# Mixture-of-experts encoder: permuted slots with skipped pads, and expert weights in one transfer of 24 KB rows

**Profiler page.** How to read it: one execution, slowest core, us unless ns; L and a number is a source line. 1 busy time by engine, 2 the same in 40 slices (tenths; PEclk the granted TensorE clock), 3 DMA queues, 4 the chain that set the end, 5 groups by cost and what they waited for, 6 DMA issues and landing times.

```text
span 1887.1 us, 49501 instructions
## 1 busy us (share of the span) xinstructions
PE 1753.0 (93%) x19916; PEld 1188.1 (63%) x19917; DVE 630.7 (33%) x1320; ACT 245.8 (13%) x457; POOL 667.9 (35%) x800
## 2 busy tenths in 40 slices
PE   6999998999999999999939999899999999999991
PEld 4576556667767667677614455666777767677770
DVE  4634353322332223222142244433223222233214
ACT  0045120101111011011102112000011101110110
POOL 0200004445554555544320000444455544545532
PEclk9999999999999999999969999999999999999996
DMA  7440045999999999999941224389999999999983
GB/s 286 112 161 1 22 179 198 328 353 371 386 382 383 351 378 369 369 378 381 346 143 67 89 101 186 142 320 345 365 388 374 384 366 379 365 389 388 373 273 106
DMA packets 102808, 532.14 MB, mean 282 GB/s; under 512 B 19484, under 2 KB 21276, under 8 KB 52816
## 3 DMA queue, kind: packets, MB, share of 16 engines
q1 hardware_dynamic: 65808, 435.58, 57.7%
q0 software_dynamic: 31568, 81.34, 17.1%
q10 hardware_dynamic: 5360, 14.20, 2.1%
HBM read 492.15 MB, written 49.61 MB: 287 GB/s over the span
## 4 chain that ended last, share of the span: by engine, by line
DMA 41%; PE 41%; issue 9%; POOLq 4%; DVE 2%; POOL 1%; ACTq 0%; ACT 0%; DVEq 0%; SPq 0%
PE ps L542 39%; DMA sum<-work 38%; POOLq L1525 3%; DMA xperm<-tokens,work 3%; PE ps L802 1%; PE ps L557 1%; POOL xperm L1550 1%; DVE xres L1120 1%; POOLq L1531 1%; DMA lnp<-in_ln_in_b 0%; DVE work L1109 0%; DVE xres L1123 0%; POOL sum L1571 0%; POOL work L1545 0%; DMA xperm<-sum 0%
## 5 line engine op out<-in xcount | busy, mean ns | idle before, releaser
L542 PEld LDWEIGHTS ps<-work,ring 128*64 128x64 f32 x16384 | 697.2, 141 | 98.4 <-issue 83.4
L542 PE MATMUL ps<-work,ring 128*64 128x96 f32 x16384 | 721.0, 250 | 11.2 <-DVE work L1305 10.0
L542 PE MATMUL ps<-ring,work 128*96 128x512 f32 (+1 forms) x1152 | 526.3, 601 | 6.4 <-DVE work L1313 4.8
L1550 POOL DMA_INDIRECT xperm<-tokens,work x384 | 397.0, 1034 | 198.6 <-POOL work L1545 109.3
L1571 POOL DMA_INDIRECT sum<-work x128 | 188.7, 1474 | 483.5 <-issue 464.5
L542 PEld LDWEIGHTS ps<-ring,work 128*96 128x96 f32 (+1 forms) x1152 | 182.0, 166 | 262.3 <-issue 248.4
L1322 DVE TENSOR_TENSOR work<-work,ps 128x192 f32<-128x192 f32 x128 | 45.3, 354 | 606.0 <-PE ps L542 463.7
L1305 DVE STREAM_TRANSPOSE work<-xperm 128x768 f32<-128x768 f32 x128 | 125.0, 977 | 204.9 <-DMA xperm<-tokens,work 204.9
L965 ACT ACTIVATE work<-ps,work 96x512 f32<-96x512 f32 x128 | 87.5, 684 | 807.8 <-PE ps L542 770.2
L542 PE MATMUL ps<-ring,xT 128*128 128x512 f32 (+1 forms) x384 | 156.2, 565 | 0.3 <-DVE xT L1463 0.3
L1518 POOL DMA_DIRECT2D tokens<-xperm x8 | 4.4, 555 | 395.3 <-ACT xperm L926 395.3
(11 more groups left out here) (135 smaller groups left out, 705.9 us busy)
## 6 DMA issues: line engine op xcount, KB each, us to landing
ring<-in_exp_w_gate SPq DMA_DIRECT2D x128, 1024.0 KB
ring<-in_exp_w_up SPq DMA_DIRECT2D x128, 1024.0 KB
ring<-in_exp_w_down SPq DMA_DIRECT2D x128, 1024.0 KB
xperm<-tokens,work POOLq DMA_INDIRECT x384
ring<-in_o_w_in SPq DMA_DIRECT2D x8, 768.0 KB
sum<-work POOLq DMA_DIRECT2D x8, 512.0 KB, 9.7
tokens<-xperm POOLq DMA_DIRECT2D x8, 512.0 KB, 2.9
xperm<-sum ACTq DMA_DIRECT2D x8, 512.0 KB, 5.4
```

Source lines behind the costliest of these rows:

```text
L542: return nc.tensor.matmul(o, lhsT, rhs, start=first, stop=last)
L1550: pool.indirect_dma_start(out=xg[0:rows, u, k, :], out_offset=None, in_=xs[l].rearrange("t (a c) -> (t a) c", a=4), in_offset=bass.Indirec ...
```

**Old kernel.**

| what | value |
|---|---|
| time, median of 3 runs | 1890.52 us (1884.18 to 1891.2) |
| profiled execution, its own time | 1889.03 us |
| profiled execution, span | 1887.1 us |
| TensorE (PE) busy | 1753.0 us, 93% |
| weight loads of TensorE (PEld) busy | 1188.1 us |
| VectorE (DVE) busy | 630.7 us |
| GpSimd (POOL) busy | 667.9 us |
| ScalarE (ACT) busy | 245.8 us |
| moved by the DMA engines | 532.14 MB, 282 GB/s on average |
| queue q1 (SyncE's and ScalarE's transfers) | 65808 packets, 435.58 MB, 57.7% of the 16 engines' span |
| queue q0 (GpSimd's transfers) | 31568 packets, 81.34 MB, 17.1% |
| chain that ended last | DMA 41%, PE 41%, issue 9% |

**Reference program.**

```python
def moe_ffn(x, router_w, router_b, w_gate, w_up, w_down, sh_gate, sh_up, sh_down):
    ...
    _, eidx = lax.top_k(jnp.where(emask, sel, -jnp.inf), TOP_K)          # 8 of 64 experts per token
    ...
    def expert_block(args):
        toks, rw, e = args
        xb = x_pad[toks]
        hb = jax.nn.silu(xb @ w_gate[e]) * (xb @ w_up[e])                # 1024 -> 256, twice
        return (hb @ w_down[e]) * rw[:, None].astype(xb.dtype)           # 256 -> 1024
    ...
    routed = jax.ops.segment_sum(yb.reshape(P, D), row_tok, num_segments=T + 1)[:T]
    shared = (jax.nn.silu(xt @ sh_gate) * (xt @ sh_up)) @ sh_down
    return (routed + shared).reshape(B, S, D)
```

**Patch.** The slots are permuted: slot s takes the token of rank `s % 6 * 16 + s // 6`, so that an expert's real rows and its pads are spread evenly over the 96 slots. GpSimd reads no counts and does not branch: it always issues 128 partitions per gather and 96 rows per scatter, and the scatter's bound now lets it skip the pads, whose index lies past row 511. The host lays gate, up and down side by side in one array of 24 KB per partition, and SyncE loads an expert by one transfer whose rows are 24 KB.

```diff
+EXPERT_STEP = 16
 def full_value(item):
-    return PER_ITEM * (item // SLOTS + 1)
+    return sum(EXPERT_STEP if is_expert(k) else PER_ITEM for k in range(slot_of(item), item + 1, SLOTS))
...
             def load_expert(l, e, slot):
-                g, u, d = expert(slot)
-                for dst, name in ((g, "exp_w_gate"), (u, "exp_w_up")):
-                    sp.dma_start(dst, t[name][l, bass.ds(e, 1), :, :].rearrange("a (p j) f -> p (a j) f", j=NK))\
-                        .then_inc(slot_full[slot], 16)
-                sp.dma_start(d, t["exp_w_down"][l, bass.ds(e, 1), :, :].rearrange("a (p c) d -> p (a c) d", c=FC))\
+                sp.dma_start(ring[:, slot:slot + 1, :], t["exp_w"][l, bass.ds(e, 1), :, :].rearrange("a p c -> p a c"))\
                     .then_inc(slot_full[slot], 16)
...
-                def by_rows(n, steps, above, move):
-
-                    count = pool.value_load(cnt_tab[0:1, bass.ds(n, 1)], min_val=0, max_val=T)
-
-                    def choose(i):
-                        if i == len(above):
-                            move(steps[i])
-                            return
-                        with pool.If(count > above[i]):
-                            move(steps[i])
-                        with pool.Else():
-                            choose(i + 1)
-                        pool.nop()
-
-                    choose(0)
...
-                    for k in range(BLOCKS - 1):
-                        block_in(k, P)
-
-                    by_rows(n, (P, 32), (NB - 32,), lambda rows: block_in(BLOCKS - 1, rows))
+                    for k in range(BLOCKS):
+                        block_in(k)
...
-                    by_rows(n, ROW_STEPS, ROW_STEPS[1:], lambda rows: pool.indirect_dma_start(
-                        out=acc[l], out_offset=bass.IndirectOffsetOnAxis(ap=idx_cur[0:rows, u:u + 1], axis=0),
-                        in_=ysb[0:rows, b, :], in_offset=None, bounds_check=T + NB - 1, oob_is_err=True,
-                        compute_op=ALU.add).then_inc(scattered[b], 16))
+                    pool.indirect_dma_start(
+                        out=acc[l], out_offset=bass.IndirectOffsetOnAxis(ap=idx_cur[0:NB, u:u + 1], axis=0),
+                        in_=ysb[0:NB, b, :], in_offset=None, bounds_check=T - 1, oob_is_err=False,
+                        compute_op=ALU.add).then_inc(scattered[b], 16)
...
+def rank_of_slot():
+
+    return np.arange(NB) % (NB // 16) * 16 + np.arange(NB) // (NB // 16)
...
-    c[:, 704:704 + NB] = np.arange(NB)
+    c[:, 704:704 + NB] = rank_of_slot()
...
+    arrays["exp_w"] = np.concatenate([np.reshape(inputs[n], (DEPTH, E, P, 2 * D))
+                                      for n in ("exp_w_gate", "exp_w_up", "exp_w_down")], axis=-1)
```

More of the change, by code:

```diff
@@ L47 @@
 QUADS = E // 4
-ROW_STEPS = (NB, 80, 64)
 LEVELS = -(-T // NB)
@@ L64, in slot_of, with is_expert @@
     return item % SLOTS
+def is_expert(item):
+    return any(first <= item < first + E for first in IT_EXP)
 def full_value(item):
-    return PER_ITEM * (item // SLOTS + 1)
+    return sum(EXPERT_STEP if is_expert(k) else PER_ITEM for k in range(slot_of(item), item + 1, SLOTS))
 def build(nc, t, out):
@@ L321, in body @@
                 sp.nop()
-                for dst, name in ((of_gate, "exp_w_gate"), (of_up, "exp_w_up")):
-                    sp.dma_start(dst, t[name][l, bass.ds(e, 1), :, :].rearrange("a (p j) f -> p (a j) f", j=NK))\
-                        .then_inc(s["of_w"], 16)
-                sp.dma_start(of_down, t["exp_w_down"][l, bass.ds(e, 1), :, :].rearrange("a (p c) d -> p (a c) d", c=FC))\
-                    .then_inc(s["of_w"], 16)
+                w = t["exp_w"][l, bass.ds(e, 1), :, :].rearrange("a p (i c) -> p (a i) c", c=2 * D)
+                for i, dst in enumerate((of_gate, of_up, of_down)):
+                    sp.dma_start(dst.rearrange("p j f -> p (j f)").unsqueeze(1), w[:, i:i + 1, :]).then_inc(s["of_w"], 16)
                 sp.wait_ge(s["of_w"], q * 48 + 48)
@@ L681, in expert_step @@
                     slot = slot_of(IT_EXP[l] + u)
-                    pe.wait_ge(slot_full[slot], (n - u) * (PER_ITEM // SLOTS) + full_value(IT_EXP[l] + u))
+                    pe.wait_ge(slot_full[slot], (n - u) * (EXPERT_STEP // SLOTS) + full_value(IT_EXP[l] + u))
                     pe.wait_ge(xgT_done, n + (base + 1))
@@ L1547, in gather, with block_in @@
                     pool.sem_inc(pool_tick, 1)
-                    def block_in(k, rows):
+                    def block_in(k):
                         pool.indirect_dma_start(
-                            out=xg[0:rows, u, k, :], out_offset=None, in_=xs[l].rearrange("t (a c) -> (t a) c", a=4),
-                            in_offset=bass.IndirectOffsetOnAxis(ap=idx4_cur[0:rows, BLOCKS * u + k:BLOCKS * u + k + 1], axis=0),
+                            out=xg[:, u, k, :], out_offset=None, in_=xs[l].rearrange("t (a c) -> (t a) c", a=4),
+                            in_offset=bass.IndirectOffsetOnAxis(ap=idx4_cur[:, BLOCKS * u + k:BLOCKS * u + k + 1], axis=0),
                             bounds_check=4 * T - 1, oob_is_err=False).then_inc(gathered[u], 16)
-                    for k in range(BLOCKS - 1):
-                        block_in(k, P)
-                    by_rows(n, (P, 32), (NB - 32,), lambda rows: block_in(BLOCKS - 1, rows))
+                    for k in range(BLOCKS):
+                        block_in(k)
                 def scatter(n, u, first):
@@ L1658 @@
         "o_v_ln_g", "o_v_ln_b", "o_w_spatial", "o_b_spatial", "o_w_out", "ln_mix_g", "ln_mix_b", "ln_ffn_g", "ln_ffn_b",
-        "router_w", "router_b", "exp_w_gate", "exp_w_up", "exp_w_down", "sh_w_gate", "sh_w_up", "sh_w_down"]
+        "router_w", "router_b", "sh_w_gate", "sh_w_up", "sh_w_down"]
 def kernel(**inputs):
```

**Estimate beforehand.** It took DMA to set the pace in the expert stages, TensorE close behind. Pads, larger rows and GpSimd's shorter loop summed to 0.42 us per expert, times 128 is 54 us: 1890.5 - 54 = 1836 us, range 1797 to 1874.

**Outcome.** Run time went up by 4.9%.

The changed kernel takes 1980.34 us (median of 4 runs, 1973.28 to 2004.07) against 1889.51 us: slower by 4.9%, ratio 1.0486 with a 95% interval of 1.0431 to 1.054. The profiled execution is the longest of the four, 2004.07 us with a span of 2001.7 us; it is read for where time goes, and the ratio is taken without it.

What follows compares the result with a forecast made beforehand.

Steps and rivals of the forecast that it cites:

- the price of longer packets: Expert loads on q1: larger weight rows cut packets from 24 to 8 per DMA engine and expert, guessed gain 0.1 to 0.3 us.
- DMA sets the pace: Expert stages: two large queues fill 78.7% and 23.3% of the engines' time, TensorE close behind; an expert starts every 10.08 us.
- The pads, put at 0.25 us per expert by their bytes: Scatters on q0: 588 KB per expert against 524 KB of real rows, some 15 rows go away, saving 0.25 us.
- the sum: Expert stages: gains total 0.35 to 0.55 us per expert, likeliest 0.42, times 128 is 54 us.
- the branches' removal: GpSimd ahead of each scatter: losing count loads and branches shortens the loop of scatters; no size given.
- TensorE's floor of 9.4 us per expert: Expert stages: TensorE without stalls needs 37.6 us for four experts; waiting is 0.68 us per expert, 87 us over 128.
- 1803 us from it: Whole kernel: the time, about 1803 us, if faster transfers gave full use of TensorE's slack.
- The rival: Expert stages: small packets wait behind longer ones; scatter landings over 10.5 us set a 10.6 us period, 1955 us; slower: 0.07.

**Why the prediction was wrong.**

The prediction was 1836 us, between 1797 and 1874, with 0.87 on faster; the kernel took 1980.34 us, 4.9% more than before. The main cause is the transfer of 24 KB rows: put alone into the kernel before, it made it 7.2% slower (2020.99 us against 1885.59 us, ratio 1.0723, 1.069 to 1.0755). With the slots alone and the loads in 8 KB rows the kernel took 1845.29 us (ratio 0.9784). The direction failed on one term, the price of longer packets.

**The step that failed: fewer, longer packets counted as a gain of 0.1 to 0.3 us per expert.** The throughput has next to nothing to give: three packets of 8 KB take 927 ns and one of 24 KB 914 ns. With 8 rows per engine and expert that is 8 x 13 ns, 0.1 us, the low end of the term. What the long row changes is how long others wait. By these times a gather's or scatter's packet that finds a load's packet ahead of it in its engine can wait up to 914 ns instead of 309, and it is one of several in its transfer; the wait of a single packet was not measured. Scatters landed after 8.0 us at the median (10.2 at most) before, after 9.2 us (11.9) with the 24 KB rows alone, and after 10.1 us (16.2) in the changed kernel, in the same stretch of 300 us. The Trainium skill, "DMA: Bandwidth & Descriptors", section "Queues, rings and completion order", says that an engine takes turns between its queues packet by packet; by that rule a longer packet on one queue delays each packet of another, and the landings agree. That it is the row and not the number of transfers is shown by one transfer per expert with 8 KB rows, 1848.92 us, and by rows of 16 and 8 KB, 1880.16 us, in between.

**How late landings became time.** Scatters don't overlap, so one starts when the one before has landed and GpSimd has come to the next issue. With the 24 KB rows alone a scatter started every 11.16 us instead of every 10.13 (350 to 650 us), while the time from a landing to the next issue stayed at 1.95 us at the median (half of the landings are on record), against 1.89 us. So there the loss is the longer landing in the chain of scatters: 1.03 us per expert times 128 is an estimate of 132 us, and 135 us were measured. In the changed kernel, without branches, that step is at most 1.0 us in 16 of 24 cases in the same stretch, and the chain sets the pace in these too. In the other 8 it is 2.1 to 7.4 us, and a second path counts, which goes through the gathers and TensorE.

The gathers are issued by GpSimd in one line with the scatters. At the median they landed no later, after 6.1 us in the changed kernel and 6.7 us with one transfer of 8 KB rows, but single ones took up to 13.8 us instead of 7.6; over the whole kernel VectorE waited 430.5 us for gathered rows, 204.9 us before. VectorE turns the rows of the expert after next, and only then compares tokens for the next index table. TensorE needs that table at the start of every group of four experts. Near 480 us VectorE waited for gathered rows, and TensorE for VectorE. After the stall a scatter was issued only at 500.83 us, 7.4 us after the landing before it: the down product whose rows it adds began at 495.07 us. The timeline of the changed kernel (start us, us, engine line; idle time before it in brackets):

```profile
485.31 0.98 DVE L1303 STREAM_TRANSPOSE work<-xperm 128x768 f32<-128x768 f32 x1 [16.06 <-DMA xperm<-tokens,work]
486.22 0.52 DVE L1248 TENSOR_TENSOR work<-work,consts 128x384 bf16<-128x384 f32 x1
486.65 0.74 DVE L1311 TENSOR_SCALAR work<-ps,work 96x512 f32<-96x512 f32 x1
486.89 0.61 PE L540 MATMUL ps<-work 128*96 x4 [13.98 <-DVE work L1248]
```

The total of this one wait of TensorE was 24.9 us before, 102.7 us in the changed kernel, 108.1 us with the 24 KB rows alone, 6.9 us with the slots alone, and none with 24 KB rows and no scatters, a kernel that took 1814.72 us. While TensorE stands still it frees no ring slot and no load starts (none did between 472.6 and 498.9 us), and the DMA engines run dry. The windows of the changed kernel (busy us and instructions of PE, PEld, DVE, ACT, POOL, then granted clock, DMA share, GB/s):

```profile
470.00:475.00 5.00, 2.90 (x18) 1.35 (x16) 0.00 (x0) 0.00 (x0) 2.19 (x3) 1.00 1.02 340
475.00:480.00 5.00, 0.00 (x0) 0.00 (x0) 0.00 (x0) 0.68 (x1) 1.13 (x2) 0.70 0.94 401
480.00:485.00 5.00, 0.00 (x0) 0.00 (x0) 0.00 (x0) 0.00 (x0) 3.54 (x5) 0.50 0.74 257
485.00:490.00 5.00, 3.11 (x24) 2.16 (x26) 2.08 (x3) 0.00 (x0) 1.95 (x4) 0.50 0.06 19
```

So full engines turn into empty ones, 0.06 and 19 GB/s at the end of the stall, and that capacity is lost. The profiled spans differ by 2001.7 - 1887.1 = 114.6 us, more than the 91 us of the medians, as the profiled execution took 2004.07 us. On TensorE they appear as 77.8 us of this wait, 19.8 us more of busy time (1772.8 against 1753.0), and 19.5 us more of idle time put down to issue (21.1 against 1.6), 117 us together. This tells where TensorE stood, and not what made it stand: it has to wait somewhere for a chain of scatters that is slower than itself.

**"DMA sets the pace" was read from the wrong view.** It rested on the shares of the two large queues, 78.7% and 23.3% of the engines' time. Full queues alone don't tell what sets the pace: with the slots alone the two queues took just as much, 80.2% and 22.0%, and an expert started every 9.74 us instead of 10.08. The chain that ended last named it: 38% of the span was the landing of scatters, and in the stages each period of 10 us was a landing of 8 us and 2.0 us of GpSimd, one after the other. That chain set the pace before. A kernel paced by DMA's throughput would not mind a few instructions of GpSimd, but with its branches put back on the slots alone, and the same transfers, it took 1892.73 us instead of 1845.29 us.

**The pads, put at 0.25 us per expert by their bytes, were not the gain.** The bytes that went away were fewer than the sum had: GpSimd's queue moved 81.34 MB in the whole kernel before and 76.62 MB after, 37 KB less per expert where the prediction took 64 KB from one stretch. But with the pads skipped, the slots permuted and the branches kept, the kernel took 1892.73 us, 0.4% more than before, and scatters landed after 8.3 us. The gain of 2.2% came with the branches' removal, which the prediction named without a price: 1.0 us less from a landing to the next issue, about half of it given back by the landing (8.5 us against 8.0).

**What held.** TensorE's floor of 9.4 us per expert, and 1803 us from it, fit: without scatters it had no such wait left at 1814.72 us. The rival named the right mechanism, small packets behind packets three times as long and the chain of scatters, and 1955 us. It had a chance of only 0.07, though no row priced the gain that stood against it. It wanted landings above 10.5 us; 9.2 and 10.1 at the median were enough. Its period of 10.6 us had next to nothing for GpSimd's step from a landing to the next issue, which was 1.0 us at the median without branches and 1.9 with them: 10.1 + 1.0 = 11.1 us is already more than the 10.08 us per expert before. TensorE's wait for late gathers is a path that neither the sum nor the rival had.

What is open: the branches' removal without skipped pads was not run, so an effect of the pads that shows only once the branches are gone isn't excluded. Whether the length of the load's packets counts or their number against the small ones wasn't told apart, as the bytes fix one by the other. The kernel without scatters was not run with 8 KB rows. Permuted order and skipped pads were not run apart, and how the wait of a packet divides between gathers and scatters was not measured.

**What to carry to other kernels.**

Where small transfers with a latency that matters share the DMA engines with a bulk stream, the bulk row's size is a setting of that latency: here 8 KB rows cost next to nothing in rate (927 ns for three against 914 ns for one of 24 KB), and joining them cost 7% of the time. One transfer per expert was harmless; one row of 24 KB per partition was not. Before calling a stage bound by DMA because its queues are full, look at the chain that ended last: a serial loop of landing, a few instructions and the next issue can set the pace, and then a microsecond of branches ahead of the issue counts for more than bytes: with the branches kept, the 6% of the small queue's bytes that went away (76.62 MB against 81.34) gained nothing.

**What the runs showed of the hardware.**

- A row of 24,576 bytes went as a single packet of 914 ns at the median, 8,192 bytes as one of 309 ns, 16,384 bytes as one of 611 ns: 26.5 to 26.9 GB/s each, so the rate of an engine hardly depends on the row from 8 KB up. The Trainium skill, "DMA: Bandwidth & Descriptors", section "Bandwidth", tells of a small fixed overhead per packet; the trace agrees that it is small, (927 - 914) / 2 = 6.5 ns for each packet saved.
- TensorE's granted clock fell from 1.00 to 0.50 (from 2.4 to 1.2 GHz) during the stall of 13.98 us and was still 0.50 as work began again: the 128 matmuls of the next gate and up took 6.41 us instead of 5.50. So this stall cost a little more than its own length; TensorE's 19.8 us of extra busy time over the kernel fit that, but were not taken apart.
- Pads spread over the slots break the gathers into more packets. Before, with the skipped pads at the end, nearly all of their data went in packets of 4096 bytes; with the permuted slots, 960 packets of 2056 and 650 of 3076 bytes appear in 300 us. Fewer bytes did not land sooner: a scatter landed after 8.3 us with pads skipped and branches kept, 8.0 us before.
